# Decoder block: the normalised rows are transposed by DMA instead of by TensorE

### What is the reference?

```python
def swiglu(x, w1, w3, w2):
    return (jax.nn.silu(x @ w1) * (x @ w3)) @ w2
...
        h = h + 0.5 * swiglu(rmsnorm(h, ffn1_norm[l]), ffn1_w1[l], ffn1_w3[l], ffn1_w2[l])

        u = rmsnorm(h, mix_norm[l])
        proj = u @ w_in[l]
        u_pool, q, k, v, g = jnp.split(
            proj, [POOL_WIDTH, POOL_WIDTH + RET_WIDTH, POOL_WIDTH + 2 * RET_WIDTH,
                   POOL_WIDTH + 3 * RET_WIDTH], axis=-1)
        a = pool_mixer(u_pool, pool_w[l], pool_scale[l])
        b = retention(q, k, v, g, ret_norm[l])
        h = h + jnp.concatenate([a, b], axis=-1) @ w_out[l]

        h = h + 0.5 * swiglu(rmsnorm(h, ffn2_norm[l]), ffn2_w1[l], ffn2_w3[l], ffn2_w2[l])
    return rmsnorm(h, final_norm)
```

### Which lines change?

The TensorE transposes of all three norms and their evictions are gone. ScalarE's queue issues one transposing DMA for each block of 128 tokens, from `xnb` straight into `xnT` or `xmT`, with one semaphore for each of the four blocks of a tile. ScalarE waits for VectorE's write to `xnb` before it issues, and the next norm of the same block waits for that transfer before it overwrites `xnb`. The issues stand one block behind the norms; in the projections they stand between the evictions of v and g. The diff, cut to its core:

```diff
-            def tr(n, tt, base):
-                e.wait_ge(s_xnb, 4 * n + tt + 1)
-                if tt >= 2:
-                    e.wait_ge(s_xTa if tt == 2 else s_xTd, 2 * n + 1)
-                pbf = psum[base + tt % 2][:].bitcast(BF)
-                for kc in range(KC):
-                    r = e.transpose(out=pbf[:, kc * 128:(kc + 1) * 128],
-                                    in_=xnb[:, tt, kc * 128:(kc + 1) * 128], identity=ident[:])
-                r.then_inc(s_tr, 1)
-
             def gate_up(ti, ff, f):
                 a = a_idx(ti, ff)
                 if f == 0:
                     n = n2_idx(ti) if ff else n1_idx(ti)
-                    e.wait_ge(s_xTa, 2 * n + 2)
-                    e.wait_ge(s_xTd, 2 * n + 2)
+                    for tt in range(NTT):
+                        e.wait_ge(xT_sem[tt], 16 * (n + 1))
...
             def project(ti, j, fi, c):
                 n = nm_idx(ti)
                 if fi == 0:
-                    e.wait_ge(s_xTa if c % 2 == 0 else s_xTd, 2 * n + c // 2 + 1)
+                    e.wait_ge(xT_sem[c], 16 * (n + 1))
...
             def norm(n, hb, tt):
                 i = 4 * n + tt
                 if i >= 4:
-                    e.wait_ge(s_tr, i - 3)
+                    e.wait_ge(xT_sem[tt], 16 * n)
                     e.wait_ge(s_rstd, i - 3)
...
-            def evict_T(dst, n, tt, base):
-                e.wait_ge(s_tr, 4 * n + tt + 1)
-                e.activation(out=dst[:, :, tt * 128:(tt + 1) * 128],
-                             in_=psum[base][:].bitcast(BF).rearrange("p (k t) -> p k t", k=KC),
-                             func=AF.Copy).then_inc(s_xTa, 1)
+            def transpose(dst, n, tt):
+                e.wait_ge(s_xnb, 4 * n + tt + 1)
+                e.dma_start_transpose(out=dst[:, :, tt * 128:(tt + 1) * 128],
+                                      in_=xnb[:, tt, :]).then_inc(xT_sem[tt], 16)
+
+            def transpose1(ti, tt):
+                if ti > 0:
+                    e.wait_ge(s_pa, a_idx(ti, 0) * 2 * NF)
+                transpose(xnT, n1_idx(ti), tt)
+
+            def transpose2(ti, tt):
+                e.wait_ge(s_pa, a_idx(ti, 1) * 2 * NF)
+                transpose(xnT, n2_idx(ti), tt)
+
+            def transpose_mix(ti, tt):
+                if ti > 0:
+                    e.wait_ge(s_wo, 8 * ti)
+                transpose(xmT, nm_idx(ti), tt)
...
                 take_v(ti, 0)
                 take_qkT(ti, 1)
+                if nxt:
+                    transpose1(ti + 1, 0)
                 take_v(ti, 1)
                 if nxt:
                     norm1(ti + 1, 2)
                 take_v(ti, 2)
                 take_qkT(ti, 2)
+                if nxt:
+                    transpose1(ti + 1, 1)
                 take_v(ti, 3)
                 if nxt:
                     norm1(ti + 1, 3)
@@
                 take_qkT(ti, 3)
                 take_g(ti, 1)
                 if nxt:
-                    evict_T(xnT, n1_idx(ti + 1), 0, 0)
+                    transpose1(ti + 1, 2)
                 take_g(ti, 2)
                 take_g(ti, 3)
                 if nxt:
-                    evict_T(xnT, n1_idx(ti + 1), 2, 0)
+                    transpose1(ti + 1, 3)
                 for c in range(NTT):
                     take_u(ti, c)
...
                 for tt in range(NTT):
                     norm2(i, tt)
-                evict_T(xnT, n2_idx(i), 0, 0)
-                evict_T(xnT, n2_idx(i), 2, 0)
+                    if tt >= 1:
+                        transpose2(i, tt - 1)
+                transpose2(i, 3)
                 for tt in range(NTT):
                     norm_mix(i + 1, tt)
+                    if tt >= 1:
+                        transpose_mix(i + 1, tt - 1)
                 if i == last - 1:
                     break
                 for f in range(NF):
                     silu(i, 1, f)
-                    if f == 2:
-                        evict_T(xmT, nm_idx(i + 1), 0, 4)
-                    if f == 4:
-                        evict_T(xmT, nm_idx(i + 1), 2, 4)
+                    if f == 1:
+                        transpose_mix(i + 1, 3)
```

More of the change, by code:

```diff
@@ L118, in build_nc @@
         s_xnb = sem("s_xnb")
-        s_tr = sem("s_tr")
-        s_xTa = sem("s_xTa")
-        s_xTd = sem("s_xTd")
+        xT_sem = [sem(f"xT{i}") for i in range(NTT)]
         s_pa = sem("s_pa")
@@ L365, in projections @@
                         e.wait_ge(s_h, h_done(kind, src, 1, 2 * c))
-                        if ti == last and c == 0:
-                            e.wait_ge(s_xTa, 2 * nm_idx(ti) + 2)
                     else:
@@ L372, in projections @@
                         e.wait_ge(s_h, h_done(kind, src, 1, 2 * c + 1))
-                        if ti == last and c == 0:
-                            e.wait_ge(s_xTd, 2 * nm_idx(ti) + 2)
                     else:
@@ L377, in projections @@
                     project(ti, 2 * c + 1, 1, c)
-                    if ti == 0 and c == 1:
-                        tr(nm_idx(0), 3, 0)
                     if c == 2:
@@ L403, in projections @@
                         kv_product(ti, 3)
-                    if nxt and c >= 1:
-                        tr(n1_idx(ti + 1), c - 1, 0)
                 for c in range(NTT):
@@ L408, in projections @@
                     project(ti, 16 + c, 4, c)
-                    if nxt and c == 0:
-                        tr(n1_idx(ti + 1), 3, 0)
             def scores(ti, c):
@@ L539, in tensor_program @@
             e.wait_ge(id_sem, 16)
-            for tt in range(NTT):
-                tr(0, tt, 0)
             for f in range(NF):
@@ L548, in tensor_program @@
                 down(0, 0, 1, tt)
[L549 to L553, removed]
             for i in range(last):
@@ L564, in tensor_program @@
                         wout(i, dh, tt)
-                a_end = (a_idx(i + 1, 0) + 1) * NF
                 for tt in range(NTT):
@@ L568, in tensor_program @@
                     down(i + 1, 0, 0, tt)
[L569 to L573, removed]
                 for tt in range(NTT):
@@ L580, in tensor_program @@
                     gate_up(i, 1, f)
[L581 to L584, removed]
                 for dh in range(2):
@@ L587, in tensor_program @@
                         if dh == 0:
[L588 to L593, removed]
+                            e.wait_ge(s_h, h_done("b1", i + 1, 1, tt))
                         else:
@@ L598, in tensor_program @@
                 gate_up(last - 1, 1, f)
[L599 to L603, removed]
             projections(last, False)
@@ L613, in tensor_program @@
                     wout(last, dh, tt)
-            a_end = (a_idx(last - 1, 1) + 1) * NF
             for tt in range(NTT):
@@ L617, in tensor_program @@
                 down(last - 1, 1, 0, tt)
[L618 to L622, removed]
             for tt in range(NTT):
@@ L816, in scalar_program @@
                 norm1(0, tt)
-            evict_T(xnT, 0, 0, 0)
-            evict_T(xnT, 0, 2, 0)
+                if tt >= 1:
+                    transpose1(0, tt - 1)
+            transpose1(0, 3)
             e.wait_ge(c_sem, 80)
@@ L821, in scalar_program @@
                 silu(0, 0, f)
[L822 to L827, removed]
+            for tt in range(NTT):
+                norm_mix(0, tt)
+                if tt >= 1:
+                    transpose_mix(0, tt - 1)
+            transpose_mix(0, 3)
             for i in range(last):
@@ L850, in scalar_program @@
                 silu(last - 1, 1, f)
-                if f == 2:
-                    evict_T(xmT, nm_idx(last), 0, 4)
-            evict_T(xmT, nm_idx(last), 2, 4)
+                if f == 1:
+                    transpose_mix(last, 3)
             projections(last, False)
@@ L859, in scalar_program @@
                 norm2(last, tt)
-            evict_T(xnT, n2_idx(last), 0, 0)
-            evict_T(xnT, n2_idx(last), 2, 0)
+                if tt >= 1:
+                    transpose2(last, tt - 1)
+            transpose2(last, 3)
             for tt in range(NTT):
@@ L902, in final_norm @@
                                        op0=ALU.mult, op1=ALU.mult).then_inc(s_y, 1)
[L904 to L908, removed]
             def act(ti, ff, f):
@@ L970, in projections @@
                 rope_k(ti, 1)
-                if ti == 0:
-                    evict_T(xmT, nm_idx(0), 3, 0)
                 rope_k(ti, 2)
@@ L986, in projections @@
                 state(ti, 3)
-                if nxt:
-                    evict_T(xnT, n1_idx(ti + 1), 1, 0)
-                    evict_T(xnT, n1_idx(ti + 1), 3, 0)
             def mask_scores(ti, c):
@@ L1044, in wout_and_norm2 @@
                 norm2(ti, 3)
[L1046 to L1052, removed]
             e.memset(eps_t[:], EPS).then_inc(s_eps, 1)
@@ L1057, in vector_program @@
                 norm1(0, tt)
-            evict_T(xnT, 0, 1, 0)
-            evict_T(xnT, 0, 3, 0)
             e.wait_ge(c_sem, 80)
@@ L1075, in vector_program @@
```

(9 more changed lines are left out.)

### What did one profiled run look like?

One profiled execution on the slowest core, in us unless ns is written; L12 is line 12 of the kernel. 1 busy time (PEld: TensorE's weight loads), 2 busy tenths in 40 slices (PEclk: granted clock), 3 DMA queues, 4 the chain that ended last, 5 costly groups with the idle time before them and its releaser, 6 DMA issues.

```text
span 2535.7 us, 36283 instructions; the slowest of 8 cores (2514.1 to 2535.7 us)
## 1 busy us (share of the span) xinstructions
PE 2371.7 (94%) x12188; PEld 1119.8 (44%) x12188; DVE 807.0 (32%) x1301; ACT 793.3 (31%) x1521; POOL 248.4 (10%) x313
## 2 busy tenths in 40 slices
PE   3958999689999899999999989999999999999997
PEld 1424444235444454444444444444544444444443
DVE  1105232034331523215232342324332152352322
ACT  2104522016221452214522153312622145235211
POOL 1014001021000300003000120003000030030000
PEclk9979999899999999999999999999999999999999
DMA  9999559994443643536435454445344364344361
GB/s 204 231 221 235 156 144 219 220 258 147 154 148 127 208 141 114 184 131 213 141 109 191 146 182 143 156 149 194 133 138 161 114 224 142 137 150 142 123 212 64
DMA packets 119409, 418.76 MB, mean 165 GB/s; under 512 B 13760, under 2 KB 17984, under 8 KB 119232
## 3 DMA queue, kind: packets, MB, share of 16 engines
q1 hardware_dynamic: 101856, 355.58, 41.3%
q0 software_dynamic: 16944, 59.28, 12.6%
q10 hardware_dynamic: 432, 1.57, 0.2%
HBM read 400.17 MB, written 58.72 MB: 181 GB/s over the span
## 4 chain that ended last, share of the span: by engine, by line
PE 78%; DMA 15%; issue 2%; ACT 2%; DVE 1%; SPq 1%; POOL 0%; DVEq 0%; ACTq 0%; POOLq 0%
PE ps L305 42%; PE ps L316 22%; DMA ring<-wf 8%; PE ps L328 5%; PE ps L535 4%; DMA scr<-ring 4%; DMA h<-x 3%; PE ps L287 2%; ACT xnb L641 1%; SPq L1245 1%; SPq L1240 1%; ACT v_tok L695 1%; PE ps L440 0%; DVE R L960 0%; PE ps L421 0%
## 5 line engine op out<-in xcount | busy, mean ns | idle before, releaser
L305 PE MATMUL ps<-xnT,ring 128*128 128x512 bf16 x5632 | 1247.3, 380 | 20.0 <-DMA ring<-wf 14.4
L305 PEld LDWEIGHTS ps<-xnT,ring 128*128 128x128 bf16 x5632 | 547.2, 98 | 668.2 <-issue 34.5
L316 PE MATMUL ps<-ring,actT 128*128 128x512 bf16 x2816 | 633.6, 386 | 45.3 <-DMA ring<-wf 45.3
L914 DVE TENSOR_TENSOR actT<-silu,ps 128x512 bf16<-128x512 f32 x352 | 241.5, 686 | 1000.3 <-PE ps L305 876.4
L316 PEld LDWEIGHTS ps<-ring,actT 128*128 128x128 bf16 x2816 | 276.9, 99 | 384.7 <-issue 70.0
L681 ACT ACTIVATE silu<-ps 128x512 f32<-128x512 f32 x352 | 210.3, 598 | 692.3 <-PE ps L305 684.7
L328 PE MATMUL ps<-ring,xmT 128*128 128x512 bf16 x1280 | 301.7, 389 | 0.2 <-issue 0.2
L920 DVE SCALAR_TENSOR_TENSOR h<-ps,h 128x512 f32<-128x512 f32 x128 | 88.4, 691 | 499.8 <-PE ps L316 499.8
L641 ACT ACTIVATE xnb<-h 128x1024 bf16<-128x1024 f32 x96 | 101.8, 1060 | 369.3 <-DVE h L920 129.8
L328 PEld LDWEIGHTS ps<-ring,xmT 128*128 128x128 bf16 x1280 | 125.1, 100 | 139.8 <-issue 13.4
L1185 POOL DMA_DIRECT2D y<-h x32 | 17.4, 545 | 1599.1 <-DVE h L900 1599.1
(11 more groups left out here) (73 smaller groups left out, 1152.8 us busy)
## 6 DMA issues: line engine op xcount, KB each, us to landing
ring<-scr SPq DMA_DIRECT2D x560, 512.0 KB, 4.0
ring<-wf POOLq DMA_DIRECT2D x80, 512.0 KB, 24.3
scr<-ring SPq DMA_DIRECT2D x80, 512.0 KB, 11.7
h<-x SPq DMA_DIRECT2D x32, 512.0 KB, 13.4
y<-h POOLq DMA_DIRECT2D x32, 512.0 KB, 3.7
rope<-c_rope SPq DMA_DIRECT2D x8, 256.0 KB, 4.3
gain<-gains ACTq DMA_DIRECT2D x3, 512.0 KB, 11.1
gain<-gains SPq DMA_DIRECT2D x1, 512.0 KB, 25.5
```

The costliest lines, as they stand in the source:

```text
L305: r = e.matmul(out=psum[2 * (f % 2) + half][:], lhsT=w[:, half, kc, :], rhs=xnT[:, kc, :], start=(kc == 0), stop=(kc == KC - 1))
L316: r = e.matmul(out=psum[4 + tt][:], lhsT=actT[:, f, tt * 128:(tt + 1) * 128], rhs=w[:, m % 4, :], start=(f == 0), stop=(f == NF - 1))
L914: e.tensor_tensor(out=actT[:, f, :], in0=silu_t[f % 2][:], in1=psum[2 * (f % 2) + 1][:], op=ALU.mult).then_inc(s_act, 1)
```

### How fast was the old version?

| | |
|---|---|
| time, median of 3 runs | 2543.08 us (2541.84 to 2543.27) |
| the profiled execution | 2537.25 us, span 2535.7 us |
| spans of the 8 cores | 2514.1 to 2535.7 us |
| TensorE busy | 94% (2371.7 us, 12188 matmuls) |
| VectorE, ScalarE, GpSimd busy | 32%, 31%, 10% |
| transposes of the norms (line 287) | 768 matmuls |
| chain that ended last | TensorE 78%, DMA 15% |
| HBM read, written | 400.17 MB, 58.72 MB |

### What was predicted before the run?

TensorE was taken to bound the kernel from the second tile on, DMA the opening. 2543 - 34 (transposes removed) + 21 (norm1 waits) + 26 (opening) = 2556 us, range 2503 to 2650.

### Faster or slower?

Slower: a run takes 1.7% more time than it did.

The changed kernel takes 2586.57 us in the median (2582.65 to 2588.41) where the kernel before takes 2543.18 us (2541.84 to 2543.73): the ratio is 1.0169, 95% interval 1.0152 to 1.0187. It is slower by 43 us.

The account below looks back on a forecast made before the run.

Parts of the forecast that it names:

- the two right places: TensorE bounds the kernel from the second tile on; in the opening, at 180 to 232 us, the DMA share is 1.01.
- 34 us of gain: Outside the opening: 76 of the 96 removed groups of TensorE transposes give back 0.45 us each, 34 us.
- 21 us of waits in the steady tiles: Norm1 in the projections: its last transpose is not hidden, a wait of 3 us in each of seven tiles, 21 us.
- 26 us in the opening: Opening: some 20 transposes take DMA time from the weights that bound it, 1.3 us each by size, 26 us.
- Its case for a faster kernel: Transposes land in under 5 us and take little from loads: both costs vanish, 2543 - 38 = 2505 us; faster 0.40.
- the 4 to 8 us of the estimate: Time for one DMA transpose of 256 KB, estimated from plain loads of twice that size: 4.0 us quiet, 13.4 us among others.
- norm2 and the mixer's norm hide their landing: Norm2 and the mixer's norm: down projections or gate/up blocks hide the 4 to 8 us of a transpose.
- a transpose would cost what its size and its short rows cost: Each added 256 KB transpose: 4 to 8 us, judged from plain loads, its short rows eating the advantage in size.

### Why was the prediction wrong?

The prediction named the right direction and the two right places, a steady part where TensorE is the bound and an opening where DMA is, but forecast 2556 us (13 us slower) where 2586.57 us (43 us slower) was measured. The main cause of the outcome is the opening, the first pass over the weights, up to the second output projection. Each 256 KB transpose moves as some 1,000 rows of 256 bytes through DMA engines that are saturated with casts and write-backs, lands after tens of us (41 us in the median for three of the mixer's norm of the first tile), and holds the issuing engine while it drains. The second output projection begins 77.5 us late, and the rest of the span gives back 28.0 us.

That the place is the opening: with the transposes of the first five norms alone on DMA the kernel took 2603.72 us against 2550.11 us of the kernel before; with these five alone on TensorE it took 2522.63 us against 2545.83 us. Two things make up its loss. One is the number of rows: with plain copies of the same bytes in the same short rows, nothing transposed, the second output projection began 49.9 us late, and in rows of 2 KB 1.6 us late (2508.19 us against 2550.11 us for the whole kernel). The other is the transposing itself: the plain copies in short rows took 2544.09 us against 2545.83 us, neither faster nor slower than before (ratio 0.9998, 0.9979 to 1.0017). So the short rows use up what the steady tiles give back, and the transposing on top of them makes the change a loss.

The sum came out as near as it did partly by luck: it charged 34 us of gain, 21 us of waits in the steady tiles and 26 us in the opening; measured were 28.0 us of gain with the steady waits already in it, and 77.5 us. The 21 us that never came hid part of the miss in the opening. Its case for a faster kernel also took off 38 us where its own term is 34.

- **That 76 groups of TensorE transposes on the path give back 34 us (0.45 us each).** The mechanism held, the size was somewhat high. After the second output projection the changed kernel is 28.0 us shorter on the slowest core, 22 us in the median of the cores up to the last output projection. Work that left TensorE's path was mostly gained, since the waits that came in its place there are small: 5.4 us for SiLU, 1.9 for `xmT`, 1.8 for `xnT`.
- **That norm1 in the projections exposes about 3 us of waiting in each of seven tiles, 21 us.** This step failed. TensorE waited 1.8 us for `xnT` in the whole steady part. Away from the opening the transposes land in 4.2 us in the median, inside the 4 to 8 us of the estimate, and the four projections that stand between cover that.
- **That some 20 transposes in the opening cost 1.3 us each by their size, 26 us.** This is the step that decided, and it failed by a factor of three: 77.5 us instead of 26. It priced a transfer by its bytes, as a share of a saturated resource. But the same bytes, copied in 128 long rows for each block, cost 1.6 us there, in 1024 short rows 49.9 us. What counts is how long a transfer with many rows takes to get through, and who waits for it: TensorE for 89.7 us before the first gate/up block (before, it began its transposes at 30.6 us and the first gate/up block at 37.7 us), up to 33.8 us at a time at the first projections. The Trainium skill, in "DMA: Bandwidth & Descriptors", section "Queues, rings and completion order", says that each DMA engine goes round the queues that have work, one packet of rows at a time; the landing that fell from 37 us (median of three plain copies in short rows at the first tile's mixer norm) to 11 us with long rows in full queues agrees with such turns, though no run here shows the turns themselves.
- **That norm2 and the mixer's norm hide their landing.** True for the landing in later tiles, false for the issue, which the prediction gave no price at all. With a transpose still draining, the next issue held ScalarE 32.19 us in front of two SiLU activations of the second FFN, and TensorE waited 21.6 us for them, while `xmT` itself was not needed before the next projections. With the first two norms alone on TensorE, this wait (22.6 us) was still there, and the second output projection began 25.0 us later than with the first five on TensorE. How much of the 77.5 us is the held issue alone, no run separates.
- **That a transpose would cost what its size and its short rows cost.** This step failed too. Nothing in the prediction set transposing apart from copying, and the ratio to the kernel before is 1.0169 with transposes and 0.9998 with plain copies in the same short rows, some 43 us apart. In the profiled executions 28 us of that lie in the opening on the slowest core (755.92 against 728.33 us to the second output projection). The share of the engines' time that ScalarE's queue (queue 10, which carries the transposes) took between 205 and 300 us tells more. A row of a transpose held an engine 0.506 x 95 us x 16 / 4262 = 0.18 us there, and 0.185 x 35 us x 16 / 4224 = 0.025 us in a steady tile.

The changed kernel, DMA from 205 to 300 us (busy tenths and GB/s in 40 slices, then queue 10), and under it the same queue from 940 to 975 us:

```profile
DMA  9999999999999997999999999999999999951799
GB/s 240 191 231 195 254 199 243 223 233 64 86 124 130 147 146 141 119 110 95 101 91 78 80 75 54 46 60 26 24 26 38 308 332 212 276 158 66 224 295 252
...
q10 hardware_dynamic: 4262, 1.06, 50.6%
...
q10 hardware_dynamic: 4224, 1.05, 18.5%
```

The engines read as busy while the rate falls from over 200 to 24 GB/s, until about 279 us; the last transpose of the norm, issued at 266.1 us, lands 24.2 us later.

### What carries over to other kernels?

Before work is moved from a compute engine to DMA, count the rows of the transfer, not only its bytes, and look at what else is in the queues at that place: here the same kind of transfer was nearly free in the steady state, and 20 of them cost 77.5 us in the opening. Look also at what stands behind the issue on its engine: where the queue backed up, one issue held ScalarE 32.19 us, and the SiLU behind it waited, though nobody was waiting for the data. A change whose sign differs between phases is best made for one phase only; with the first five norms left on TensorE it was a gain of 0.8% (2522.63 against 2545.83 us).

### What did the runs show of the hardware?

- **An issue that blocks.** A transposing DMA's issue took 1.25 us on ScalarE at best and up to 32.19 us with others before it still draining. A plain copy in short rows took 0.60 us at best and up to 27.3 us, one in long rows never over 0.67 us. The first issue of each norm in the opening was short (1.96, 1.33, 1.60 us); the ones behind it were held.
- **Engine time of one 256 KB transfer inside SBUF.** From the share of queue 10 (ScalarE's, with the transfers in question and the load of the norms' gains, 0.2%) of a whole span: transposed 0.092 x 2585.2 / 96 = 2.5 us of all 16 engines, plain in short rows 0.048 x 2554.0 / 96 = 1.3 us, plain in long rows 0.027 x 2506.6 / 96 = 0.7 us. The first contains the slow transfers of the opening; for the four transfers of one steady stretch each (35, 40 and 50 us long) it is 0.185 x 35 / 4 = 1.6 us transposed, 0.116 x 40 / 4 = 1.2 us in short rows and 0.055 x 50 / 4 = 0.7 us in long rows. The Trainium skill, in "Advanced Engine Details and Errata", section "X-Bar Transpose (TRN2)", has transpose DMAs as fast as regular ones; here they needed 3.5 times the engine time of the plain copy with long rows and 1.9 times that of the same short rows over the whole span, and 2.4 and 1.4 times in those steady stretches.
- **A collapse on some cores.** The fall of the DMA rate (to 24 to 29 GB/s) shows on four of the eight cores in the first tile's mixer norm, from 205 to 300 us (queue 10 at 46 to 58% for some 4,200 to 4,800 rows), while the other four moved 8448 rows there with 18 to 23%. With plain copies in the same short rows all eight moved 8320 rows with about 10%. Queue 10 in that window, core 0 of the changed kernel and then the slowest core with plain copies in short rows:

```profile
q10 hardware_dynamic: 8448, 2.10, 19.8%
...
q10 hardware_dynamic: 8320, 2.10, 10.1%
```

  The second output projection begins at 737 to 756 us on the four and at 702 to 727 us on the others, where before it was at 668 to 678 us on all eight. With only the first five norms on DMA the opening issues nearly the same transposes, and the slow stretches fell mostly elsewhere: in the second tile's mixer norm (430 to 520 us) queue 10 took 30 to 45% on five cores, which begin the second output projection at 740 to 761 us, and 10 to 14% on three, which begin it at 713 us. With plain copies in short rows all eight begin it at 708 to 728 us. So a core without the collapse was no later with transposes than with plain copies, and the collapse is where these traces show transposing to cost more. That it is the whole of the 43 us between the two kernels is not shown, and what starts it is left open.
